# Second mixer of a two-block network: a head's steps in another order, and the sum of squares as two rounded products

**Profile.** The page is one execution under the profiler, slowest core; times in us unless marked ns, Lnnn a source line. Parts: engine busy times, 40 slices in busy tenths (PEclk is TensorE's granted clock), DMA queues, the critical chain, the costliest instruction groups (busy, mean ns, idle before and its releaser), DMA issues.

```text
span 2292.7 us, 31346 instructions
## 1 busy us (share of the span) xinstructions
PE 2239.2 (98%) x12303; PEld 1825.9 (80%) x12303; DVE 929.8 (41%) x1521; ACT 878.8 (38%) x1253; POOL 1221.2 (53%) x1058
## 2 busy tenths in 40 slices
PE   8999999999999989999999999999999999999998
PEld 6777777688888767777768888877888889889897
DVE  5556554511111631666561111147554236414233
ACT  4343343624224443555463423336333224222223
POOL 3665666645454465888754454445312245555555
PEclk9999999999999999999999999999999999999999
DMA  5222212232222222211233222222321113333232
GB/s 157 74 63 85 74 66 82 68 107 91 91 91 92 92 82 74 65 56 56 60 101 99 91 91 91 92 98 73 101 55 38 56 56 92 92 93 92 92 97 78
DMA packets 236567, 189.68 MB, mean 83 GB/s; under 512 B 9295, under 2 KB 225804, under 8 KB 236316
## 3 DMA queue, kind: packets, MB, share of 16 engines
q1 hardware_dynamic: 234190, 183.78, 26.0%
q10 hardware_dynamic: 2254, 4.18, 0.6%
HBM read 185.83 MB, written 2.10 MB: 82 GB/s over the span
## 4 chain that ended last, share of the span: by engine, by line
PE 86%; POOL 5%; DVE 4%; ACT 3%; issue 2%; DMA 0%; SPq 0%; DVEq 0%; ACTq 0%; POOLq 0%
PE ps L2890 43%; PE ps L3163 12%; PE ps L1457 8%; PE ps L666 4%; PE ps L3029 3%; PE ps L2932 2%; POOL hdd L447 2%; PE ps L2942 2%; POOL hdd L445 1%; PE ps L1808 1%; POOL w_lo L1963 1%; PE ps L1558 1%; DVE a_lo L2617 1%; PE ps L734 1%; PE ps L3296 1%
## 5 line engine op out<-in xcount | busy, mean ns | idle before, releaser
L1963 POOL TENSOR_TENSOR w_lo<-raw,w_hi 128x512 fp32r<-128x512 f32 (+2 forms) x756 | 911.1, 1239 | 903.7 <-ACT w_hi L2141 887.3
L2141 ACT ACTIVATE w_hi<-raw 128x2048 fp32r<-128x2048 f32 (+2 forms) x187 | 324.6, 1737 | 525.8 <-PE ps L2890 348.4
L2890 PE MATMUL ps<-b_hi,w_hi 128*128 128x512 f32 (+1 forms) x1080 | 360.9, 359 | 2.0 <-POOL w_lo L1963 2.0
L2890 PE MATMUL ps<-b_hi,w_lo 128*128 128x512 f32 (+1 forms) x1080 | 361.8, 360 | 0.0
L2890 PE MATMUL ps<-b_lo,w_hi 128*128 128x512 f32 (+1 forms) x1080 | 360.3, 359 | 0.0
L2890 PEld LDWEIGHTS ps<-b_hi,w_hi 128*128 128x128 f32 x1080 | 193.0, 188 | 36.8 <-POOL w_lo L1963 2.5
L2890 PEld LDWEIGHTS ps<-b_hi,w_lo 128*128 128x128 f32 x1080 | 191.7, 188 | 32.2 <-issue 0.5
L2890 PEld LDWEIGHTS ps<-b_lo,w_hi 128*128 128x128 f32 x1080 | 191.9, 188 | 31.7
L2890 PE MATMUL ps<-a_hi,w_lo 128*128 128x512 f32 x512 | 202.5, 396 | 0.0
L2890 PE MATMUL ps<-a_lo,w_hi 128*128 128x512 f32 x512 | 201.3, 393 | 0.0
L2890 PE MATMUL ps<-a_hi,w_hi 128*128 128x512 f32 x512 | 201.1, 393 | 0.0
(11 more groups left out here) (436 smaller groups left out, 4303.3 us busy)
## 6 DMA issues: line engine op xcount, KB each, us to landing
raw<-in_mlp_w_dram SPq DMA_DIRECT2D x128, 512.0 KB, 4.3
raw<-in_w_up_dram SPq DMA_DIRECT2D x44, 512.0 KB, 5.0
raw<-in_ssd_w_in_dram SPq DMA_DIRECT2D x40, 512.0 KB, 4.8
raw<-in_hgrn_w_in_dram SPq DMA_DIRECT2D x48, 256.0 KB, 3.3
raw<-in_w_in_dram SPq DMA_DIRECT2D x24, 512.0 KB, 5.2
raw<-in_w_down_dram SPq DMA_DIRECT2D x20, 512.0 KB, 3.9
raw<-in_ssd_w_out_dram SPq DMA_DIRECT2D x16, 512.0 KB, 4.2
raw<-in_ple_w_gate_dram SPq DMA_DIRECT2D x12, 512.0 KB, 4.0
```

The source lines that it names most:

```text
L1963: last = nc.gpsimd.tensor_tensor(w_lo[:, slot, piece], raw[:, slot, i * q:(i + 1) * q], w_hi[:, slot, piece].bitcast(F32), ALU.subtract)
L2141: nc.scalar.activation(w_hi[:, slot, at:at + n], raw[:, slot, 0:n], ACT.Copy).then_inc(whi_ready, 1)
L2890: last = nc.tensor.matmul(ps[:, b + s, 0:nn], w[:, k, m * P:(m + 1) * P], v[:, k, c0 + s * nn:c0 + (s + 1) * nn], start=(k == 0 and first) ...
```

**Old kernel.**

| What | Value |
| --- | --- |
| time, median of 3 runs | 2296.9 us (2294.72 to 2297.18) |
| the profiled execution's own time | 2294.56 us |
| its span in the profile | 2292.7 us |
| TensorE matmul busy | 2239.2 us (98%) |
| TensorE weight load busy | 1825.9 us (80%) |
| VectorE busy | 929.8 us (41%) |
| ScalarE busy | 878.8 us (38%) |
| GpSimd busy | 1221.2 us (53%) |
| granted TensorE clock, mean | 0.997 |

**Computes.**

```python
def hgrn2_mixer(u, w_in, lb, norm_w, w_out):
    q, fz, v, g = jnp.split(u @ w_in, 4, axis=-1)
    log_f = jnp.logaddexp(jnp.log(lb), jnp.log1p(-lb) + jax.nn.log_sigmoid(fz))
    k = (1.0 - lb) * jax.nn.sigmoid(-fz)
    ...
    def step(s_prev, inp):
        q_, kk, v_, b_ = inp          # b_: cumulative sum of log_f in the chunk
        dec = jnp.exp(jnp.where(mask, b_[:, :, None] - b_[:, None, :], -jnp.inf))
        scores = jnp.einsum('blhk,bshk,blshk->bhls', q_, kk, dec)
        o = jnp.einsum('bhls,bshv->blhv', scores, v_) + jnp.einsum('blhk,bhkv->blhv', q_ * jnp.exp(b_), s_prev)
        ...
    _, o = lax.scan(step, s0, (qc, kc, vc, b_cs))
    o = rms_norm(o, norm_w).reshape(b, seq, D_MODEL) * jax.nn.silu(g.astype(jnp.float32))
    return o.astype(u.dtype) @ w_out
```

**Modification.** The sum of squares: ScalarE writes the square a second time, rounded, into `hs_hi`; VectorE subtracts it from the fp32 square into `hs_lo`; two products with a rounded `ones_r` are summed in place of one fp32 product. The order: ScalarE begins the next head (exponential of level 0, `hq`, `hk`, exponential of level 1) before it waits for the sum of squares, and level 5 stands before a weight unit. GpSimd's first product of a head waits for `hq` alone, its second for `hk`. TensorE runs 18 slices ahead of the heads in place of 16, and 5 and 1 around the sum of squares in place of 3 and 3.

```diff
         hst2 = sb("hst2", [P, 3, P], F32, hg)
...
+        hs_hi = sb("hs_hi", [P, T], F32R, hg)
+        hs_lo = sb("hs_lo", [P, T], F32R, hg)
+        ones_r = sb("ones_r", [P, P], F32R, hg)
...
 # hgrn_pool
                     if i == 0:
-                        pool.wait_ge(k_ready, h + 1)
+                        pool.wait_ge(free_act, FA_HGRN + 2 * h + 1)
                     d = hdd[:, i % 4]
                     nc.gpsimd.tensor_tensor(halves_of(d, m, True), halves_of(d, m, True),
                                             halves_of(hq[:], m, True), ALU.mult).then_inc(w_ready, 1)
+                    if i == 0:
+                        pool.wait_ge(k_ready, h + 1)
                     nc.gpsimd.tensor_tensor(halves_of(d, m, False), halves_of(d, m, False),
                                             halves_of(hk[:], m, False), ALU.mult).then_inc(w_ready, 1)
...
 # hgrn_act
             def begin(h):
                 level(h, 0)
-                level(h, 1)
                 act.wait_ge(tile_done, t0 + (8 + 3 * h + 2))
                 nc.scalar.activation(hq[:], bank[0], ACT.Copy).then_inc(free_act, 1)
                 act.wait_ge(free_dve, h + (FD_HGRN + 1))
                 nc.scalar.activation(hk[:], hlk[:], ACT.Exp, scale=-1.0).then_inc(k_ready, 1)
-
+                level(h, 1)
+
+            nc.scalar.activation(ones_r[:], ones, ACT.Copy).then_inc(osq_ready, 1)
...
                 level(h, 4)
+                level(h, 5)
                 unit(3 * h + 5)
                 act.wait_ge(vt_done, h + 1)
                 nc.scalar.activation(hvt[:], bank[4].rearrange("p (c v) -> p c v", c=NCH), ACT.Copy).then_inc(vt_ready, 1)
-                level(h, 5)
                 level(h, 6)
...
                 nc.scalar.activation(hkd[:], bank[6], ACT.Square).then_inc(osq_ready, 1)
+                nc.scalar.activation(hs_hi[:], bank[6], ACT.Square).then_inc(osq_ready, 1)
                 if h < 7:
                     unit(3 * h + 7)
+                    begin(h + 1)
                 act.wait_ge(ovar_done, h + 1)
                 own.did(nc.scalar.activation(hqe[:], bank[4], ACT.Ln, scale=1.0 / P, bias=lneps[:, 0:1]))
                 own.wait()
                 nc.scalar.activation(bank[5], hqe[:], ACT.Exp, scale=-0.5).then_inc(orstd_ready, 1)
-                if h < 7:
-                    begin(h + 1)
                 act.wait_ge(on_ready, h * 2 + 2)
...
 # hgrn_dve
                     level(h + 1, 1)
+                dve.wait_ge(osq_ready, 2 * h + 3)
+                nc.vector.tensor_tensor(hs_lo[:], hkd[:], hs_hi[:].bitcast(F32), ALU.subtract).then_inc(osq_low, 1)
                 dve.wait_ge(orstd_ready, h + 1)
...
 # hgrn_pe
-            fill(16)
+            fill(18)
...
                 last.then_inc(o_done, 1)
-                fill(3)
-                pe.wait_ge(osq_ready, h + 1)
-                nc.tensor.matmul(bank[4], ones, hkd[:], start=True, stop=True).then_inc(ovar_done, 1)
-                fill(3)
+                fill(5)
+                pe.wait_ge(osq_ready, 2 * h + 3)
+                nc.tensor.matmul(bank[4], ones_r[:], hs_hi[:], start=True, stop=False)
+                pe.wait_ge(osq_low, h + 1)
+                nc.tensor.matmul(bank[4], ones_r[:], hs_lo[:], start=False, stop=True).then_inc(ovar_done, 1)
+                fill(1)
```

More of the change, by code:

```diff
@@ L49 @@
 FD_HGRN = BASE + GROUPS * 14 + BLOCKS * 8 + 8
+FA_HGRN = FA_PLE[0] + 8 + 8
 FD_PROJ = FD_HGRN + 8 + 8 + BLOCKS * 8 + 8 + 24
@@ L407, in two_blocks @@
         NS = NL + 1
-        sc_clear = sem("sc_clear")
+        osq_low = sem("osq_low")
         def sq_slot(k):
@@ L571, in hgrn_dve @@
             dve.wait_ge(alo_ready, ALO[3] + KD)
-            nc.vector.memset(hsc[:], 0.0).then_inc(sc_clear, 1)
+            own.did(nc.vector.memset(hsc[:], 0.0))
             def forget(n):
@@ L616, in hgrn_dve @@
             level(0, 1)
-            dve.wait_ge(sc_clear, 1)
+            own.wait()
             for h in range(8):
@@ L658, in hgrn_pe @@
             fa0, blo0, wlo0 = fa(), b_at(), chunk(3)
+            assert fa0 == FA_HGRN, (fa0, FA_HGRN)
             def tile_slice(n, k, b, hi, lo):
```

**Predicted.** It took TensorE as nearly never idle in the heads, paced in places by GpSimd. Seven turns gain 4.2 us, the first head about 0.6 us, the tail loses about 0.6 us; forecast 2292.3 us, range 2288.5 to 2296.0.

**After the run.** Change in run time: +0.22%.

The changed kernel takes 2299.36 us (median of 20 runs) where the kernel before takes 2294.25 us (20 runs beside it): ratio 1.0022, 95% interval 1.0016 to 1.0029. It is slower by 5.1 us. The profiled execution has a span of 2297.2 us, 4.5 us over that of before.

What follows compares the result with a forecast made beforehand.

Steps and rivals of the forecast that it cites:

- the gain of 0.6 us for each of seven turns: Second mixer's heads: GpSimd gains 0.45 us plus some 0.2 us, TensorE could give 0.4 us plus gaps; 4.2 us taken.
- the two multiplies of the normalisation come later: ScalarE waits through VectorE's multiplies (0.75 and about 0.7 us), so hkd's exponentials end some 1.3 us later.
- 0.6 us won at the first head: Start of the second mixer's heads: the first head starts about 0.6 us earlier.
- 0.6 us lost behind the last: Behind the last head: sum two slices later, fewer slices left to cover the normalisation, about 0.6 us lost.
- 0.5 us as a delay of GpSimd's weight unit: ScalarE in each head: one more square, about 0.5 us, delays the weight rounding and GpSimd's units by as much.
- TensorE's saving: Sum of squares in each head: two rounded products take 0.46 us, not 0.86 us, freeing 0.4 us.
- The path named as the strongest way to a slower time: Late hkd exponentials and late low part stall TensorE 0.5 us per head, plus the tail's stall: about 2302 us.

Runs made afterwards that it cites:

- the split alone: Kernel before with only the sum of squares in two rounded parts, old order and slices: turn 28.17 us, ratio 1.0008 (0.9998 to 1.0017).

**Why the prediction was wrong.**

Forecast was 2292.3 us, 4.6 us below the 2296.9 us that were known of the kernel before; measured were 5.1 us above it, 2299.36 us against 2294.25 us (20 runs put the kernel before 2.65 us lower than the first three had). Slower by over 0.2% had been given a chance of 0.04. The main cause is the second square on ScalarE, and it is shown: with the new order alone and the old fp32 sum a turn from head to head takes 27.33 us; with nothing added but a second square that nobody reads it takes 28.16 us; the changed kernel takes 28.17 us, the kernel before 27.72 us.

**The step that failed: the gain of 0.6 us for each of seven turns.** A loss of 0.45 us was measured: the new order gains 0.39 us a turn, and the second square, which had no price in the sum, costs 0.83 us. The gain was worked out along the path of before (ScalarE, then GpSimd, then TensorE). That path did get shorter: GpSimd's product for the next head's decayed keys (`hkd`) begins 9.22 us after the output copy, as forecast, where it began at 9.62 us. What was left out is VectorE. The forecast saw that the two multiplies of the normalisation come later, but charged this to hkd's exponentials alone. The multiplies also stand ahead of the next head's levels 2, 3 and 4 in VectorE's queue, and the merge of level 0's scores behind those frees the bank for the scores of level 2; it begins 974.21 - 961.78 = 12.43 us after the output copy, where in the kernel before it began 972.59 - 961.59 = 11.00 us after it:

```profile
972.59 0.41 DVE L610 COPY hsc<-ps 64x256 f32<-64x256 f32 x1
```

TensorE came to wait there, 0.86 us and then 0.49 us in each turn. Writing levels 2 and 3 ahead of the multiplies took exactly these waits away, though other waits took most of their place (27.88 us a turn).

The sum itself is not added up rightly either: 4.2 us for the turns, 0.6 us won at the first head and 0.6 us lost behind the last make 4.2 us, and 0.4 us of the 4.6 us have no term. The first head won 0.27 us.

**The second square delays two paths.** The forecast counted its 0.5 us as a delay of GpSimd's weight unit, and that is there: GpSimd's first product of the next head begins 967.30 - 961.78 = 5.52 us after the output copy in the changed kernel and 965.78 - 960.75 = 5.03 us with the new order alone. But the square also stands ahead of Ln in ScalarE's queue, which the new order made the path of the normalisation: Ln begins 966.37 - 961.78 = 4.59 us after the copy, and 965.08 - 960.75 = 4.33 us with the new order alone. Moving the square behind the weight rounding left the turn at 28.13 us, but it brought neither Ln nor GpSimd's products forward. So no run tells the two delays apart.

**0.5 us became 0.83 us.** This part is read from traces, not isolated by a run. The later Ln does not make it by itself: level 2's first subtraction begins 969.22 - 961.78 = 7.44 us after the copy in the changed kernel and 968.39 - 960.75 = 7.64 us with the new order alone, where the second multiply took 1.25 us in place of 0.77 us. The time goes behind it, where GpSimd and VectorE take turns. In the changed kernel (timelines of VectorE, then GpSimd) the subtractions meet GpSimd's products:

```profile
969.22 0.95 DVE L606 TENSOR_TENSOR hdd<-hb 128x256 f32<-128x256 f32 x1
970.09 0.95 DVE L610 TENSOR_TENSOR hdd<-hb 128x256 f32<-128x256 f32 x1
970.97 0.41 DVE L606 TENSOR_TENSOR hdd<-hb 128x256 f32<-128x256 f32 x1
971.30 1.22 DVE L610 TENSOR_TENSOR hdd<-hb 128x256 f32<-128x256 f32 x1
...
974.21 0.41 DVE L617 COPY hsc<-ps 64x256 f32<-64x256 f32 x1
...
968.70 1.19 POOL L449 TENSOR_TENSOR hdd<-hdd,hq 128x256 f32<-128x256 f32 x1
969.85 0.91 POOL L453 TENSOR_TENSOR hdd<-hdd,hk 128x256 f32<-128x256 f32 x1
```

The subtraction that starts at 970.09 ends at 971.04, 0.28 us after GpSimd's product ends at 970.76; the one that starts while GpSimd waits takes 0.41 us. With the new order alone, GpSimd is waiting for hkd's exponentials just then, and three subtractions pass at full speed:

```profile
968.39 0.96 DVE L604 TENSOR_TENSOR hdd<-hb 128x256 f32<-128x256 f32 x1
969.27 0.41 DVE L608 TENSOR_TENSOR hdd<-hb 128x256 f32<-128x256 f32 x1
969.61 0.41 DVE L604 TENSOR_TENSOR hdd<-hb 128x256 f32<-128x256 f32 x1
969.94 0.41 DVE L608 TENSOR_TENSOR hdd<-hb 128x256 f32<-128x256 f32 x1
...
972.31 0.41 DVE L615 COPY hsc<-ps 64x256 f32<-64x256 f32 x1
...
970.18 1.04 POOL L457 TENSOR_TENSOR hkd<-hkd,hk 128x384 f32<-128x384 f32 x1 [1.12 <-ACT hkd L524]
```

From the start of level 2 to the merge of level 0's scores VectorE takes 972.31 - 968.39 = 3.92 us there and 974.21 - 969.22 = 4.99 us in the changed kernel, so the merge begins 0.87 us later after the output copy (12.43 us against 11.56 us). The Trainium skill, page "GPSIMD Engine Reference", section "1. Specifications", says that GpSimd shares its SBUF interfaces with VectorE, with contention for VectorE instructions that have two SBUF inputs; these rows agree, with 0.95 us in place of 0.41 us.

The changed kernel with TensorE's slices put back to 16, 3 and 3 shows the same from the other side. There the multiplies begin 970.85 - 962.48 = 8.37 us after the copy, 2.4 us later than in the changed kernel. But GpSimd then waits 2.50 us for hkd's exponentials, the six subtractions of levels 2 to 4 take 0.42 us each, and the merge begins 974.25 - 962.48 = 11.77 us after the copy, earlier than in the changed kernel:

```profile
972.24 0.42 DVE L606 TENSOR_TENSOR hdd<-hb 128x256 f32<-128x256 f32 x1
...
974.25 0.41 DVE L617 COPY hsc<-ps 64x256 f32<-64x256 f32 x1
```

Its turn is longer all the same (29.17 us), by other waits: ScalarE's for the next head's q, 2.3 us, and TensorE's for hkd's product, 0.8 us.

**TensorE's saving was sized rightly and bought nothing.** The two rounded products take 0.46 us where the fp32 product took 0.86 us. But the turn with the pair and its subtraction (28.17 us) is that with the fp32 product and the unused square (28.16 us). What the pair saves, TensorE waits: 9.4 us for VectorE's merges in seven turns with the pair, 6.6 us with the fp32 product, 0.4 us a turn between them. TensorE, 97% busy by the page of the changed kernel, was not what paced the turn. In the old order the split alone costs 0.45 us a turn by another way, the wait for the low part.

**The new order gave part of what was forecast.** Alone it takes 0.39 us off a turn, where 0.6 us were forecast for order and split together; the kernel with it is 0.9990 of before (0.9981 to 1.0000).

**The tail: the mechanism held, the price did not.** Forecast was a loss of 0.6 us because fewer slices are left behind the last sum; TensorE did wait 2.23 us there for the last low part (`a_lo`). Two slices fewer (1.39 us) and the cheaper sum (0.4 us) pay most of that: in the kernel with VectorE's levels 2 and 3 ahead of the multiplies, whose granted clock stayed at 1.00 there, the stretch from the first slice behind the last output product to the layer norm behind the mixer took 16.97 us, 0.72 us over before. In the changed kernel's profile it took 18.53 us, because TensorE's granted clock fell after the wait to 0.50 for some 3 us, its lower level of 1.2 GHz, and products came every 0.43 us in place of 0.23 us; windows of 2 us (busy time of PE, PEld, DVE, ACT and POOL with instruction counts, then granted clock, DMA share, GB/s):

```profile
1140.00:1142.00 2.00, 2.00 (x8) 1.52 (x7) 0.99 (x2) 1.24 (x2) 0.10 (x1) 0.72 0.00 0
1142.00:1144.00 2.00, 2.00 (x6) 1.54 (x5) 1.75 (x3) 0.82 (x1) 2.00 (x3) 0.50 0.00 0
```

This is one profiled execution; no row shows how often the clock falls there in the others.

The spans of the two profiles differ by 4.5 us: seven turns make 3.1 us and the tail 2.3 us, the first head gives back 0.3 us, and the untouched rest of the kernel is 0.6 us shorter.

The path named as the strongest way to a slower time (2302 us), stalls of TensorE in every head and at the tail, was right in kind. It put the stall on hkd's exponentials, where the runs showed VectorE's levels.

**What to carry to other kernels.**

When an engine's step is made later, follow everything behind it in that engine's queue, not only its direct readers: 0.4 us saved on TensorE was paid for with a square of half a microsecond in ScalarE's queue, which the new order had put on the path that ended last. The saving on the busiest engine was worth nothing here, because that engine waited in a loop through others; look at the chain of waits of one turn, and ask which chain comes next once the present one is cut. Where two engines take turns, a small delay can grow: 0.5 us more on ScalarE cost 0.83 us a turn. An order and the work it covers belong together: taking only the slices back made the turn 1.0 us longer.

**What the runs showed of the hardware that was not expected.**

- VectorE's subtractions over two SBUF operands and GpSimd's products take turns: 0.41 us alone, up to 1.23 us beside GpSimd, and GpSimd's weight unit took 4.00 us with two such subtractions and the low-part subtraction beside its start, 2.83 us without.
- Around one and the same wait of 2.23 us at the tail, TensorE's granted clock fell to 0.50 in the profiles of the changed kernel, of the new order alone and of the square behind the weight unit. It stayed at 1.00 in those with levels 2 and 3 moved and with the unused second square.
